# Keeping weights in the ring for both token blocks, and choosing heads 6 and 7 later

**Trace summary.** The page is one execution under the profiler, slowest core; times in us unless marked ns, Lnnn a source line. Parts: engine busy times, 40 slices in busy tenths (PEclk is TensorE's granted clock), DMA queues, the critical chain, the costliest instruction groups (busy, mean ns, idle before and its releaser), DMA issues.

```text
span 2178.3 us, 26903 instructions
## 1 busy us (share of the span) xinstructions
PE 1682.4 (77%) x10514; PEld 1396.8 (64%) x10514; DVE 1206.3 (55%) x3076; ACT 941.0 (43%) x1358; POOL 657.4 (30%) x629
## 2 busy tenths in 40 slices
PE   7896578655687778657877875777986877999988
PEld 5466457654556667545666764566885877688684
DVE  4578964888644556975454688545444432252212
ACT  2114554445535644554564455455644433243100
POOL 5813334334433333243333333542222221000000
PEclk9998789867899789678998876988988988999999
DMA  9879999999999999999999999999999997875695
GB/s 355 303 274 379 392 350 417 417 414 387 413 408 415 413 417 384 413 386 416 416 413 416 414 381 383 413 400 407 408 412 409 410 405 314 290 268 217 225 326 202
DMA packets 198686, 810.38 MB, mean 372 GB/s; under 512 B 12024, under 2 KB 21872, under 8 KB 131872
## 3 DMA queue, kind: packets, MB, share of 16 engines
q0 software_dynamic: 76144, 544.55, 61.2%
q1 hardware_dynamic: 121840, 263.46, 32.6%
q10 hardware_dynamic: 576, 0.66, 0.1%
HBM read 807.58 MB, written 1.05 MB: 371 GB/s over the span
## 4 chain that ended last, share of the span: by engine, by line
PE 37%; DMA 34%; DVE 18%; ACT 5%; issue 3%; POOL 2%; POOLq 0%; SPq 0%; DVEq 0%; ACTq 0%
PE bank L385 29%; DMA arena<-in_uv,eidx 18%; PE bank L665 8%; DVE arena L2192 7%; DMA ring<-in_w_in_2r 5%; DMA ring<-in_w_ffn_up 5%; DMA ring<-in_peer_w_q 3%; ACT arena L1475 2%; POOL arena L1460 2%; DMA ring<-in_w_out 2%; DVE y_tok L2119 2%; DVE y_tok L2115 1%; ACT L1475 1%; DMA ring<-in_a_w_in 1%; DVE y_tok L2155 1%
## 5 line engine op out<-in xcount | busy, mean ns | idle before, releaser
L665 PE MATMUL bank<-ident,arena 128*128 128x128 f32 x4096 | 655.3, 325 | 365.7 <-ACT arena L1475 358.8
L1460 POOL DMA_INDIRECT arena<-in_uv,eidx x512 | 561.7, 1097 | 1133.2 <-PE bank L665 995.4
L665 PEld LDWEIGHTS bank<-ident,arena 128*128 128x128 f32 x4096 | 581.1, 170 | 440.1 <-ACT arena L1475 416.8
L2192 DVE CUSTOM_DVE_ANT_0 arena<-arena,x_tok 128x1024 f32<-128x1024 f32 x512 | 619.4, 1224 | 405.6 <-DMA arena<-in_uv,eidx 401.3
L1475 ACT ACTIVATE arena<-arena,coef 128x1024 f32<-128x1024 f32 x512 | 559.5, 1141 | 147.0 <-DVE coef L2203 143.4
L385 PE MATMUL bank<-xT,ring 128*128 128x128 f32 (+2 forms) x3680 | 468.7, 289 | 60.3 <-DMA ring<-in_w_ffn_up 23.7
L385 PEld LDWEIGHTS bank<-xT,ring 128*128 128x128 f32 (+1 forms) x3680 | 449.8, 199 | 77.6 <-DMA ring<-in_w_ffn_up 24.6
L1475 ACT ACTIVATE glu<-dots 128x2 f32<-128x2 f32 x256 | 52.0, 203 | 538.2 <-DVE dots L2192 533.0
L385 PE MATMUL bank<-ring,xT 128*128 128x512 f32 (+3 forms) x384 | 160.3, 570 | 14.9 <-DMA ring<-in_w_in_2r 8.9
L1475 ACT ACT_TABLE_LOAD x129 | 165.5, 1283 | 3.1 <-PEq L2773 0.8
L385 PE MATMUL bank<-ring,mid_region 128*128 128x512 f32 (+2 forms) x424 | 127.4, 463 | 9.6 <-DMA ring<-in_w_out 7.1
(11 more groups left out here) (278 smaller groups left out, 1187.6 us busy)
## 6 DMA issues: line engine op xcount, KB each, us to landing
ring<-in_w_in_2r SPq DMA_DIRECT2D x20, 2048.0 KB
ring<-in_peer_w_q SPq DMA_DIRECT2D x16, 2048.0 KB
ring<-in_w_ffn_gate SPq DMA_DIRECT2D x10, 2048.0 KB
ring<-in_w_ffn_up SPq DMA_DIRECT2D x10, 2048.0 KB
ring<-in_w_ffn_down SPq DMA_DIRECT2D x10, 2048.0 KB
ring<-in_ple_w_gate SPq DMA_DIRECT2D x8, 2048.0 KB
ring<-in_a_w_in SPq DMA_DIRECT2D x6, 2048.0 KB
ring<-in_w_ada SPq DMA_DIRECT2D x6, 2048.0 KB
```

The costliest lines, as they stand in the source:

```text
L665: ins = nc.tensor.matmul(bank(f"pe{l}_{tb}_{c // 4}")[:, (c % 4) * P:(c % 4 + 1) * P], gath[:, s, D + c * P:D + (c + 1) * P], ident[:, :], ...
L1460: pool.indirect_dma_start(gath[:, i % SLOTS, :], None, a["uv"], bass.IndirectOffsetOnAxis(ap=eidx[:, tb, i:i + 1], axis=0)).then_inc(sem(f ...
L2192: v.tensor_tensor_reduce(out=gath[:, s, 0:D], in0=gath[:, s, 0:D], in1=xt[:, tb, :], scale=1.0, scalar=0.0, op0=ALU.mult, op1=ALU.add, acc ...
```

**Starting point.**

- median of 3 runs: 2178.68 us (2176.6 to 2179.19)
- the profiled execution: 2180.01 us, span 2178.3 us
- busy: TensorE, VectorE, ScalarE, GpSimd: 1682.4, 1206.3, 941.0, 657.4 us
- DMA moved: 810.38 MB, mean 372 GB/s
- mean granted TensorE clock: 0.867 of full speed
- chain that ended last: PE 37%, DMA 34%, DVE 18%, ACT 5%, issue 3%, POOL 2%

**Task.**

```python
# mLSTM, end of the mixer (w_out: 1024 x 1024)
out = jax.nn.sigmoid(og) * hn.reshape(B, S, H * ML_V_DIM)
mix = out @ w_out
x = layer_norm(DN_ALPHA * x + mix, ln_g[i, 0], ln_b[i, 0])

# PEER: 8 heads, product keys, top 16 experts a head
q = (xt @ w_q).reshape(T, 8, 2, 128)                 # w_q: 1024 x 2048
s = jnp.einsum('thcd,hcnd->thcn', q, sub_keys)       # sub_keys: 8 x 2 x 128 x 128
s1, i1 = lax.top_k(s[:, :, 0], 16)
s2, i2 = lax.top_k(s[:, :, 1], 16)
cand_s = (s1[..., :, None] + s2[..., None, :]).reshape(T, 8, 256)
top_s, top_pos = lax.top_k(cand_s, 16)
gates = jax.nn.softmax(top_s, axis=-1)
# for each token, 128 experts: u and v rows are gathered
act = jax.nn.gelu(jnp.einsum('thkd,td->thk', u[idx], x), approximate=False)
peer = jnp.einsum('thk,thkd->td', gates * act, v[idx])
```

**Modification.** Ring slots are no longer taken in rotation. A slot goes back to a queue of free slots when its last use is recorded, so that some can be held. Held for both blocks are: the two halves of the mLSTM's output matrix (from the first block's use before the window to the second block's in slots 22 and 23 of window 0), layer 0's keys, and query slices 2 and 3. Slice 2 is taken in slot 0 as before and kept; slice 3 of the first block moves from slot 2 to the new JOINT = slot 30, directly ahead of the second block's query work, which goes in the order 3, 0, 1, 2. The choice of the first block's heads (6,7) moves from slots 15 to 19 to slots 35 to 39, that of (4,5) from 10 to 12; the second block's choices start at slot 40 in place of 35. Window 0 has 66 slots in place of 61. Loads of slices 2 and 3, of the output halves and of the keys are made once in place of twice for layer 0.

```diff
-SECOND_UNITS = SECOND_PQ + 8
-FIRST_SLOTS = SECOND_UNITS + USTEPS * UNITS + 6
+JOINT = SECOND_PQ + 3
+UNIT_START = (None, 0, 5, 12) + tuple(JOINT + 5 + USTEPS * u for u in range(1 + UNITS))
+FIRST_SLOTS = UNIT_START[-1] + USTEPS + 6
...
+    def pq_at(l, tb, j):
+        return (j + 2) % 4 if (l, tb) == (0, 1) else j
...
-        nw = [0]
+        free_slots = deque(range(NW))
+        holder = [None] * NW
+        slot_uses = [0] * NW
+
+        def load_slot(src, kc, n, p=P):
+            s = free_slots.popleft()
+            rec = dict(kind="w", src=src, slot=s, before=holder[s], kc=kc, n=n, p=p, done=None)
+            holder[s] = rec
+            slot_uses[s] += 1
+            loads.append(rec)
+            return rec
...
+        def slot_done(rec, signal, n):
+            rec["done"] = (signal, n)
+            free_slots.append(rec["slot"])
...
         def out0(tb, half):
-            w, rec = take(rows(a["a_w_out"][0], half * 512, 512), KC, 512)
+            if tb == 0:
+                out_w[half] = take(rows(a["a_w_out"][0], half * 512, 512), KC, 512)
+            w, rec = out_w[half]
...
             tok(nm, A["hT"][tb], w, slice(0, P), 512, KC)
-            last_use(rec, nm)
+            if tb == 1:
+                last_use(rec, nm)
...
-        def pq_half(l, tb, j, half):
+        def pq_half(l, tb, j, half, fresh=True, keep=False):
             if half == 0:
-                key_w[j] = take(rows(a["peer_w_q"][l], j * 512, 512), KC, 512)
+                if fresh:
+                    key_w[j] = take(rows(a["peer_w_q"][l], j * 512, 512), KC, 512)
...
-                last_use(rec, f"pq{l}_{tb}_{j}")
+                if not keep:
+                    last_use(rec, f"pq{l}_{tb}_{j}")
...
         def scores(l, tb, j):
-            if j == 0:
+            if l and j == 0:
                 key_w["k"] = take(a["keysT"][l].unsqueeze(1), 1, 2048)
...
-            if j == 3:
+            if j == 3 and (l, tb) != (0, 0):
                 last_use(rec, nm)
...
         def first_slots():
             for i in range(FIRST_SLOTS):
-                if i < 4:
-                    pq_half(0, 0, 2 + i // 2, i % 2)
-                if i in (1, 3, 5):
+                if i < 2:
+                    pq_half(0, 0, 2, i, keep=True)
+                if i in (1, 3):
                     scores(0, 0, 1 + i // 2)
...
-                if i == SECOND_PQ + 3:
+                if i in (JOINT, JOINT + 1):
+                    pq_half(0, 0, 3, i - JOINT, keep=True)
+                if i == JOINT + 2:
                     await_T("xT1", 1)
-                if SECOND_PQ + 3 <= i < SECOND_PQ + 11:
-                    pq_half(0, 1, (i - SECOND_PQ - 3) // 2, (i - SECOND_PQ - 3) % 2)
-                for j in range(4):
-                    if i == SECOND_PQ + 6 + 2 * j:
+                for s, j in ((2, 3), (4, 0), (6, 1), (8, 2)):
+                    if i in (JOINT + s, JOINT + s + 1):
+                        pq_half(0, 1, j, i - JOINT - s, fresh=j < 2)
+                if i == JOINT + 3:
+                    scores(0, 0, 3)
+                for s, j in ((7, 0), (9, 1), (11, 2), (12, 3)):
+                    if i == JOINT + s:
                         scores(0, 1, j)
...
@@ sync @@
-                if r["i"] >= NW:
-                    s, v = done_of[r["i"] - NW]
-                    sp.wait_ge(s, v)
+                if r["before"]:
+                    sp.wait_ge(*r["before"]["done"])
...
@@ vector @@
         def unit_end(u):
-            return USTEPS * u if u < UNIT_BASE[1] else SECOND_UNITS + USTEPS * (u - UNIT_BASE[1] + 1)
+            return UNIT_START[u] + USTEPS
...
-                if i < USTEPS * (UNIT_BASE[1] - 1) or 0 <= i - SECOND_UNITS < USTEPS * UNITS:
+                if any(0 <= i - s < USTEPS for s in UNIT_START[1:]):
                     while next(c) is None:
                         yield
```

More of the change, by code:

```diff
@@ L1 @@
 import math
+from collections import deque
 from contextlib import ExitStack
@@ L385, in mm @@
             return nc.tensor.matmul(o, l, r, start=start, stop=stop)
-        nw = [0]
-        def take(src, kc, n, p=P):
[L390 to L395, removed]
+        free_slots = deque(range(NW))
[8 more added lines that the diff above has]
+            return rec
+        def take(src, kc, n, p=P):
+            rec = load_slot(src, kc, n, p)
+            s = rec["slot"]
+            pe.wait_ge(slot_loaded[s], 16 * slot_uses[s])
             v = ring[0:p, s, 0:kc * n].rearrange("p (k n) -> p k n", k=kc)
             return v, rec
+        def slot_done(rec, signal, n):
+            rec["done"] = (signal, n)
+            free_slots.append(rec["slot"])
         def last_use(rec, name):
             b, k = place[name]
-            rec["done"] = (bank_full[b], k + 1)
+            slot_done(rec, bank_full[b], k + 1)
         def ada_load(j):
[L404 to L407, removed]
+            rec = load_slot(rows(a["w_ada_2"][0], j * 512, 512), KC, 512)
+            s = rec["slot"]
             ada_order.append(j)
-            ada_at[j] = (ring[:, i % NW, :].rearrange("p (k n) -> p k n", k=KC), slot_loaded[i % NW], 16 * (i // NW + 1), rec)
+            ada_at[j] = (ring[:, s, :].rearrange("p (k n) -> p k n", k=KC), slot_loaded[s], 16 * slot_uses[s], rec)
         def ada_far(j, after=None):
@@ L529, in turn_heads @@
                 close(ins, f"hT_{tb}_{g}")
+        out_w = {}
         def out0(tb, half):
-            w, rec = take(rows(a["a_w_out"][0], half * 512, 512), KC, 512)
+            if tb == 0:
+                out_w[half] = take(rows(a["a_w_out"][0], half * 512, 512), KC, 512)
+            w, rec = out_w[half]
             if half == 0:
@@ L620, in scores @@
                 ch = j * 4 + e
-                ins = mm(o[:, e * P:(e + 1) * P], pq[:, ch, :], wk[:, 0, ch * P:(ch + 1) * P])
+                ins = mm(o[:, e * P:(e + 1) * P], pq[:, 4 * pq_at(l, tb, j) + e, :], wk[:, 0, ch * P:(ch + 1) * P])
             close(ins, nm)
-            if j == 3:
+            if j == 3 and (l, tb) != (0, 0):
                 last_use(rec, nm)
@@ L896, in first_slots @@
                     transposes("xT1", xt, KC, 1, x_ready[1], X_MIX)
-                if i == SECOND_PQ + 3:
+                if i in (JOINT, JOINT + 1):
+                    pq_half(0, 0, 3, i - JOINT, keep=True)
+                if i == JOINT + 2:
                     await_T("xT1", 1)
-                if SECOND_PQ + 3 <= i < SECOND_PQ + 11:
-                    pq_half(0, 1, (i - SECOND_PQ - 3) // 2, (i - SECOND_PQ - 3) % 2)
-                for j in range(4):
-                    if i == SECOND_PQ + 6 + 2 * j:
+                for s, j in ((2, 3), (4, 0), (6, 1), (8, 2)):
[5 more added lines that the diff above has]
+                    if i == JOINT + s:
                         scores(0, 1, j)
-                if i in (SECOND_UNITS + 10, SECOND_UNITS + 11):
-                    spread(0, i - SECOND_UNITS - 10)
+                if i in (UNIT_START[5] + 10, UNIT_START[5] + 11):
+                    spread(0, i - UNIT_START[5] - 10)
                 yield f"first {i}"
@@ L1001, in down @@
                 ins.then_inc(sem("down_used"), 1)
-                rec["done"] = (sem("down_used"), down_n[0])
+                slot_done(rec, sem("down_used"), down_n[0])
         def down_first():
@@ L1202, in compress @@
                         ins.then_inc(sem("cmp_used"), 1)
-                        rec["done"] = (sem("cmp_used"), tb + 1)
+                        slot_done(rec, sem("cmp_used"), tb + 1)
                 close(ins, nm)
@@ L1332, in _ @@
         sp.dma_start(xT[:, :, :], a["xTin"].rearrange("(k p) t -> p k t", p=P)).then_inc(sem("xT_loaded"), 16)
-        done_of = {}
         for r in loads:
             if r["kind"] == "w":
-                if r["i"] >= NW:
-                    s, v = done_of[r["i"] - NW]
-                    sp.wait_ge(s, v)
+                if r["before"]:
+                    sp.wait_ge(*r["before"]["done"])
                 dst = ring[0:r["p"], r["slot"], 0:r["kc"] * r["n"]].rearrange("p (k n) -> p k n", k=r["kc"])
                 sp.dma_start(dst, r["src"]).then_inc(slot_loaded[r["slot"]], 16)
-                done_of[r["i"]] = r["done"]
             else:
@@ L1544, in queries @@
         def queries(l, tb, j):
-            evac(f"pq{l}_{tb}_{j}", pq[:, j * 4:j * 4 + 4, :], split(4))
+            at = 4 * pq_at(l, tb, j)
+            evac(f"pq{l}_{tb}_{j}", pq[:, at:at + 4, :], split(4))
         def scores(l, tb, j):
@@ L1691, in unit_end @@
         def unit_end(u):
-            return USTEPS * u if u < UNIT_BASE[1] else SECOND_UNITS + USTEPS * (u - UNIT_BASE[1] + 1)
+            return UNIT_START[u] + USTEPS
         def first_slots():
             for i in range(FIRST_SLOTS):
+                if i == 2:
+                    queries(0, 0, 2)
                 if i in (2, 4):
-                    queries(0, 0, 1 + i // 2)
-                if i in (2, 4, 6):
                     scores(0, 0, i // 2)
@@ L1710, in first_slots @@
```

(16 more changed lines are left out.)

**Estimate beforehand.** VectorE and DMA were taken to limit layer 0's first gather window in turn. Early, 15 us of transfer less 11 us of new wait gave some 5 us; with 7.5 us later, about 13 us: 2166 us, range 2152 to 2179.

**Outcome.** The edit cost 0.91% of the run time.

The changed kernel takes 2200.22 us (2198.62 to 2208.66, 10 runs) against 2180.14 us before: ratio 1.0091, 95% interval 1.0075 to 1.0107. It is 20 us slower with 9.4 MB less to load. Its profiled execution has a span of 2201.2 us, against 2178.3.

The account below looks back on a forecast made before the run.

Parts of the forecast that it names:

- the price of the new wait: Window 0's start: slices 1 and 2 share one slot, mask rows come near 178 us, VectorE stands still 10 to 12 us longer.
- about 5 us each alone and 10 us under gathers: Load time claimed for query slices 1 and 2, loaded in turn through one slot at the start of window 0.
- The bytes were counted at the DMA rate: Layer 0's first gather window: 9.4 MB fewer at 415 GB/s, 23 us; 15 us before 285 us, 7.5 us where DMA alone binds.
- two limits: Window 0, 205 to 245 us: VectorE busy 38.25 of 40 us and DMA share 1.02, so both bind.
- The selection unit: Window 0 before 285 us, where VectorE also binds: one unit leaves, near 16 us of VectorE work.
- Its return after the 325th us: Later in window 0: the moved selection unit comes back where VectorE has 17 us spare in 40.
- The way to the other side: Window 0: slot-starved start delays first scaled rows over 20 us, five packed units keep VectorE binding; 2186 us; slower given 0.08.

**Why the prediction was wrong.**

The forecast was 2166 us (2152 to 2179), 13 us faster; measured were 2200 us, 20 us slower. The main cause: the two halves of the mLSTM's output matrix, held in two of the four ring slots, with the keys in a third, starve the start of the first gather window: slices 0, 1 and 2 of the query matrix go one after the other through the fourth. With these halves alone loaded again the kernel took 2172.0 us, 28 us less than the changed kernel's 2200.2.

- **The step that failed: the price of the new wait.** The prediction had seen that slices 1 and 2 would go through one slot (it spoke of four held slots; at that point three are held), and put VectorE's extra idle time at 10 to 12 us, with "about 5 us each alone and 10 us under gathers" for a load. TensorE waited 6.7 us for slice 1 and 19.7 us for slice 2; the work ahead of both ran 2.7 us later in that execution; and TensorE's 64 matmuls between the two waits took 10.09 us, where 96 had taken 10.91. (It stood idle from 156.9 to 163.7 us; from 160 to 168 us its granted clock was 0.50 of full speed, the 1.2 GHz level, where the kernel before had 1.00.) The mask rows, which VectorE needs to go on, were forecast near 178 us and came at 198.7. VectorE stood still for 32.2 us in place of 4.9, and the first dot product came at 210.0 in place of 178.8 us: 31 us, not 11. As no slot of the arena was freed in the meantime, DMA ran dry behind it (1 GB/s from 194 to 216 us; 161 GB/s from 205 to 245 us, against 414).
- **The load of a slice was mis-sized, alone and among gathers.** The 5 us alone are its bytes at 415 GB/s; from slice 1's issue to TensorE's start on it 7.9 us passed. The 10 us under gathers are what equal shares of the bytes would give. But between slice 2's issue at 175.04 us and TensorE's start on it at 193.47, 6.95 MB were moved: slice 2's 2.1 MB and all the 4.9 MB that were left of the eight gathers ahead of it. With the gathers held back until slice 2 had landed, TensorE waited 8.3 us for it and the kernel took 2191.3 us, 9 us less. Why the weights got so little is argued only. By the page of the changed kernel

```profile
q0 software_dynamic: 76144, 544.55, 60.9%
q1 hardware_dynamic: 117536, 254.03, 31.1%
```

  a packet of the gathers' queue carries 7.2 KB and one of the weights' queue 2.2 KB (544.55 MB / 76144, 254.03 MB / 117536). If the two took turns by these packets, the weights would get 2.2 / 9.4 = 23% of 415 GB/s, and 2.1 MB would take 22 us while gathers last. For slice 2 they lasted less long: 6.95 MB are 17 us at 415 GB/s, and any share up to 30% (2.1 of 6.95 MB) ends there, as would a load that stood behind all the gathers. For the later slice 1, with gathers going on all the time, 28.5 us passed from issue to TensorE's start, 18% of the 413 GB/s moved. The Trainium skill, "DMA: Bandwidth & Descriptors", section "Queues, rings and completion order", says that each DMA engine goes round-robin between the queue rows it has work for, a packet at a time. The same sentence makes such a packet some 9 to 17 descriptors, and no run here shows that the profile counts the same packets, or changed their size; so the split by packets is not shown.
- **A wait that was missed.** The second block's slice 1 can be loaded only after slice 3's last use, three slots of work ahead of its own turn. TensorE stood 15.7 us for it. With slice 1 taken last the kernel took 2193.5 us, 7 us less.
- **The bytes were counted at the DMA rate, 23 us, of which 15 early and 7.5 late.** In the early stretch they gave nothing that shows. From the first to the 48th dot product the changed kernel moved 47.5 MB in 144.7 us; with nothing held 55.7 MB were moved in 145.0 us. The kernel before moved 57.8 MB there in 155.0 us. A DMA share of 1.02 beside a VectorE busy 38 of 40 us had been read as two limits; with one selection unit less on VectorE, 8 MB more or less on DMA changed nothing. Nor did the output halves have to cost transfer time in that stretch: loaded again, they were issued before the first dot product. Later, 5.2 MB less came with at most 4.1 us (2167.9 us with nothing held, 2163.8 us with the halves reloaded, the rest held and slice 1 last); that is not clear of noise, and some of it is the wait that went away with it.
- **The selection unit was taken as room for the bytes; it was the gain itself.** It was sized at 16 us. VectorE's busy time from the first to the 48th dot product fell by 14.5 us (127.6 to 113.1), and 10 us of time appear, whatever the bytes. Its return after the 325th us was taken as free, since VectorE had 17 us spare in 40 there; with slice 1's wait shortened, 3 to 4 us are still lost between the 48th and the 128th. By the end nothing of it shows: the whole reordering with the queue of free slots and nothing held took 2167.9 us, the queue alone 2169.2.
- **A gain was not seen at all.** The queue of free slots, put alone into the kernel before, took 2169.2 us (ratio 0.9955, 0.9935 to 0.9974), about 10 us: 8 behind the last gather. The change thus hid more damage than its 20 us show: against the queue alone it is 31 us slower.
- **The way to the other side that was named (2186 us)** had the starved start right, with over 20 us, and the packed units wrong: with the same units and slots, and only the output halves loaded again, the kernel took 2172.0 us.

What stays open: whether slice 2 got a small share all along or stood behind the gathers that were issued before it, and what the held keys and slices alone would give without the waits of a four-slot ring.

**What to carry to other kernels.**

A buffer that is held for reuse must be priced by the loads that can no longer run ahead, not only by the bytes that it saves; and bytes saved count only where the transfers set the pace. List for every load the event that frees its slot, and see what is queued on the DMA engines at that moment. Behind a burst of eight gathers (8.4 MB) a 2 MB load kept TensorE waiting 19.7 us, where it was 8.3 alone, so either issue it before the burst or let the burst wait. Give a slot to the next load when it comes free and not by rotation; that alone was worth 10 us here.

**What the runs showed of the hardware.**

A load of 2 MB issued behind eight gathers (8.4 MB) was complete only about when the gathers were: TensorE waited 19.7 us for it, against 8.3 with no gathers beside it. A later one, with gathers going on, took 28.5 us (2.1 MB in 28.5 us is 74 GB/s, of 413). A stretch of 145 us with VectorE busy 113 us took the same time at 328 GB/s as at 384 GB/s. Starting the gathers 19 us later, counted from slice 1's issue, brought the first dot product 10 us forward.
